# Expert gate and up in sections of 512 inner columns, with the scatter and the gather moved inside the item loop

### What does this kernel compute?

```python
SEQ, D_MODEL, D_FF, N_EXPERTS, TOP_K = 256, 1024, 2816, 8, 2

def swiglu(t, w_gate, w_up, w_down):
    return (jax.nn.silu(t @ w_gate) * (t @ w_up)) @ w_down

def moe_swiglu(xt, router_w, w_gate, w_up, w_down):
    logits = (xt @ router_w).astype(jnp.float32)
    top_logit, top_idx = lax.top_k(logits, TOP_K)
    gates = jax.nn.softmax(top_logit, axis=-1)
    ...
    def expert_block(args):
        xb, e = args
        return swiglu(xb, w_gate[e], w_up[e], w_down[e])
    y_rows = lax.map(expert_block, (x_rows, block_expert)).reshape(P, D)
    return jax.ops.segment_sum(y_rows * row_gate[:, None], row_tok, num_segments=T + 1)[:T]
```

### What does the change do?

Gate and up now run in sections of 512 inner columns (five, and one of 256). A piece of a full section holds 512 rows by 512 columns, so two pieces of gate and then two of up make a section, still 33 pieces of 1 MB per item. The silu, the multiply, the transposes and the split of hm work on a section. The scatter of item i-1 moves into item i's first section: four column blocks after the gate pieces (j = 1), four after the up pieces (j = 3), two blocks to a PSUM bank, and VectorE adds two blocks at a time into hT, after its pieces 5 and 7. A scatter of zeros (memset) stands in for the item before the first, and one scatter follows the loop. The slot turn comes at j = 5, the gather of the next item at the fifth down piece (j = 26). ScalarE and VectorE split piece 2 of the next item ahead of y_hi and y_lo.

The constants and the pieces:

```diff
+SEC = 4 * P
+NSEC = -(-FF // SEC)
+WIDTHS = [min(SEC, FF - SEC * s) for s in range(NSEC)]
+GATE_UP = 2 * (FC // 2)
+GATE_END = [4 * s + 1 if WIDTHS[s] == SEC else 4 * s for s in range(NSEC)]
+UP_END = [4 * s + 3 if WIDTHS[s] == SEC else 4 * s + 1 for s in range(NSEC)]
+TURN_AT = [e for e in GATE_END[1:]] + [GATE_UP + 1]
+ONEHOT_AT, GATHER_AT, SLOTS_AT = GATE_UP - 1, GATE_UP + 4, GATE_END[1]
...
+        def item_pieces(g, u, d):
+            for s, width in enumerate(WIDTHS):
+                for w in (g, u):
+                    for r in range(0, D, SLOT * P // width):
+                        yield cols_piece(w[r:r + SLOT * P // width, :], SEC * s, width), SLOT
```

ScalarE, in its item loop:

```diff
-                    elif j < FFNN - 1:
+                    else:
                         item_high(i + 1, j + PARTS - FFNN)
...
+                    if j == SLOTS_AT:
+                        slots_turned(i)
+                    if j == GATHER_AT:
+                        gathered_high(i + 1)
                 act.wait_ge(S.parts_used, i * FFNN + 2 * FFNN)
                 for z in range(2):
                     act.activation(y_hi[0:CAP, 512 * z:512 * z + 512], ps[0:CAP, 6 + z, :], ACT.Copy,
                                    scale=gslot[0:CAP, :]).then_inc(S.y_hi_ready, 1)
-                item_high(i + 1, PARTS - 1)
-                gathered_high(i + 1)
-                act.wait_ge(S.scat_mm, i * DC + DC)
-                slots_turned(i + 1)
```

VectorE:

```diff
+            def scattered(i, first):
+
+                for k in (first, first + 1):
+                    dve.wait_ge(S.scat_mm, 4 * i + (k + 1))
+                    dve.tensor_tensor(hT[:, 2 * k:2 * k + 2, META:T],
+                                      ps[:, 6 + k % 2, :].rearrange("p (c t) -> p c t", c=2),
+                                      hT[:, 2 * k:2 * k + 2, META:T], ALU.add).then_inc(S.h_item, 1)
+
             with dve.Fori(0, n_items) as i:
                 for j in range(FFNN):
-                    s = j // 2
                     if j + PARTS < FFNN:
                         item_low(i, j + PARTS)
-                    elif j + PARTS == FFNN:
-                        item_low(i + 1, 0)
+                    else:
+                        item_low(i + 1, j + PARTS - FFNN)
+                    if j == 2:
+                        scattered(i, 0)
+                    if j == 4:
+                        scattered(i, 2)
+                    if j == ONEHOT_AT:
                         one_hot(i + 1)
...
-                item_low(i + 1, 1)
-                gathered_low(i + 1)
-                for c in range(DC):
-                    dve.wait_ge(S.scat_mm, DC * i + (c + 1))
-                    dve.tensor_tensor(hT[:, c, META:T], ps[:, c % 4, 0:SEQ], hT[:, c, META:T],
-                                      ALU.add).then_inc(S.h_item, 1)
-                slot_gates(i + 1)
-                item_low(i + 1, 2)
+            for k in (0, 2):
+                scattered(n_items, k)
```

TensorE:

```diff
+            def scatter(i, first):
+
+                if first:
+                    pe.wait_ge(S.h_item, 4 * i + 2)
+                else:
+                    pe.wait_ge(S.y_lo_ready, 2 * i + 2)
+                for k in (first, first + 1):
+                    for half in range(2):
+                        c = 2 * k + half
+                        for part, y in enumerate((y_hi, y_lo)):
+                            ins = mm(ps[:, 6 + k % 2, SEQ * half:SEQ * half + SEQ], y[0:CAP, P * c:P * c + P],
+                                     ohT[0:CAP, :], start=part == 0, stop=part == 1)
+                    ins.then_inc(S.scat_mm, 1)
...
                     ins.then_inc(S.parts_used, 1)
+                    if j == GATE_END[0]:
+                        scatter(it, 0)
+                    if j == UP_END[0]:
+                        scatter(it, 2)
+                    if j in TURN_AT:
...
+                    if j == SLOTS_AT:
+                        pe.wait_ge(S.h_item, 4 * it + 4)
                         turn_slots()
+                    if j == GATHER_AT:
+                        gather(it + 1)
```

More of the change, by code:

```diff
@@ L237, in build @@
         ohT = carve_parts("ohT", SEQ)
-        sgm = carve(2, PIECE)
-        hmTok = carve(2, PIECE)
+        sgm = carve(2, SEC)
+        hmTok = carve(2, SEC)
         hnTok = carve(NT, D)
@@ L284, in ffn_loads @@
                 yield cols_piece(u, s * PIECE, PIECE), SLOT
+            for s in range(FF // PIECE):
+                yield rows_piece(d, s * PIECE), SLOT
+        def item_pieces(g, u, d):
[3 more added lines that the diff above has]
+                        yield cols_piece(w[r:r + SLOT * P // width, :], SEC * s, width), SLOT
             for s in range(FF // PIECE):
@@ L430, in item_loads @@
             def item_loads(i, expert, first, end):
-                pieces = list(ffn_loads(*(A[n][0, expert] for n in ("moe_w_gate", "moe_w_up", "moe_w_down"))))
+                pieces = list(item_pieces(*(A[n][0, expert] for n in ("moe_w_gate", "moe_w_up", "moe_w_down"))))
                 for j in range(first, end):
@@ L802, in gathered_high @@
                     act.activation(xm_hi[:, 4 * half:4 * half + 4, :],
-                                   ps[:, 4 + half, 0:4 * CAP].rearrange("p (c t) -> p c t", c=4),
+                                   ps[:, 2 * half, 0:4 * CAP].rearrange("p (c t) -> p c t", c=4),
                                    ACT.Copy).then_inc(S.xm_hi_ready, 1)
@@ L811, in _ @@
             gathered_high(0)
-            slots_turned(0)
             act.preload_act_table(ACT.Silu)
@@ L817, in _ @@
                 for j in range(FFNN):
-                    s = j // 2
                     if j + PARTS < FFNN:
                         item_high(i, j + PARTS)
-                    elif j < FFNN - 1:
+                    else:
                         item_high(i + 1, j + PARTS - FFNN)
-                    if j % 2 and s < FC // 2:
+                    if j in GATE_END:
+                        s = GATE_END.index(j)
                         act.wait_ge(S.parts_used, i * FFNN + (FFNN + j + 1))
                         if s >= 2:
-                            act.wait_ge(S.mhid_prod, i * (FC // 2) + (s - 1))
-                        act.activation(sgm[0:CAP, s % 2, :], ps[0:CAP, s % 2, 0:PIECE],
+                            act.wait_ge(S.mhid_prod, i * NSEC + (s - 1))
+                        act.activation(sgm[0:CAP, s % 2, 0:WIDTHS[s]], ps[0:CAP, s % 2, 0:WIDTHS[s]],
                                        ACT.Silu).then_inc(S.msilu_ready, 1)
[L830 to L833, removed]
+                    if j in TURN_AT:
+                        s = TURN_AT.index(j)
+                        n = WIDTHS[s] // P
+                        act.wait_ge(S.ht_mm, i * NSEC + (s + 1))
+                        act.activation(hm_hi[:, 4 * s:4 * s + n, :],
+                                       ps[:, 4 + s % 2, 0:n * CAP].rearrange("p (c t) -> p c t", c=n),
                                        ACT.Copy).then_inc(S.hm_hi_ready, 1)
+                    if j == SLOTS_AT:
+                        slots_turned(i)
+                    if j == GATHER_AT:
+                        gathered_high(i + 1)
                 act.wait_ge(S.parts_used, i * FFNN + 2 * FFNN)
@@ L1302, in _ @@
             dve.tensor_copy(tab[:], fsum[:]).then_inc(S.table_ready, 1)
-            dve.tensor_copy(small[:, 10:11], small[:, 9:10]).then_inc(S.h_item, DC)
+            for z in (y_hi, y_lo):
+                dve.memset(z[0:CAP, :].bitcast(F32), 0.0)
+            dve.memset(ohT[0:CAP, :].bitcast(F32), 0.0).then_inc(S.y_lo_ready, 2)
             gathered_low(0)
@@ L1307, in _ @@
             dve.wait_ge(S.table_ready, 1)
-            slot_gates(0)
             n_items = dve.value_load(ntab[0:1, 0:1], min_val=NE, max_val=NE + MAXO)
+            def scattered(i, first):
[4 more added lines that the diff above has]
+                                      hT[:, 2 * k:2 * k + 2, META:T], ALU.add).then_inc(S.h_item, 1)
@@ L1310, in _ @@
             with dve.Fori(0, n_items) as i:
                 for j in range(FFNN):
-                    s = j // 2
                     if j + PARTS < FFNN:
                         item_low(i, j + PARTS)
-                    elif j + PARTS == FFNN:
-                        item_low(i + 1, 0)
-                    if j == FC + 2:
-                        one_hot(i + 1)
-                    if j % 2 and s < FC // 2:
-                        dve.wait_ge(S.msilu_ready, i * (FC // 2) + (s + 1))
-                        dve.tensor_tensor(hmTok[0:CAP, s % 2, :], ps[0:CAP, 2 + s % 2, 0:PIECE], sgm[0:CAP, s % 2, :],
-                                          ALU.mult).then_inc(S.mhid_prod, 1)
@@ new lines, in _ @@
+                    if j == 2:
[3 more added lines that the diff above has]
+                    if j == ONEHOT_AT:
+                        one_hot(i + 1)
+                    if j in UP_END:
+                        s = UP_END.index(j)
+                        w = WIDTHS[s]
```

(68 more changed lines are left out.)

### Where does the old version spend its time?

How to read it: one execution, slowest core, us unless ns; L and a number is a source line. 1 busy time by engine, 2 the same in 40 slices (tenths; PEclk the granted TensorE clock), 3 DMA queues, 4 the chain that set the end, 5 groups by cost and what they waited for, 6 DMA issues and landing times.

```text
span 1653.9 us, 27643 instructions
## 1 busy us (share of the span) xinstructions
PE 1546.4 (94%) x11077; PEld 1381.2 (84%) x11077; DVE 1082.8 (65%) x1273; ACT 845.9 (51%) x910; POOL 49.5 (3%) x43
## 2 busy tenths in 40 slices
PE   6998779899998998779899999999999999999998
PEld 5997547799998987547798897988979899798996
DVE  4554442454534565442388888888888888888887
ACT  3442221343433443221277676676767767677675
POOL 1013000000000004000000000000000000000000
PEclk9997756999999998856899999999999999999999
DMA  7530000655426430000798998989989899898993
GB/s 241 162 107 0 1 1 1 220 166 176 177 77 182 140 128 0 2 0 1 229 291 313 349 376 297 348 325 348 380 294 351 323 348 383 290 354 318 348 387 123
DMA packets 273982, 353.89 MB, mean 214 GB/s; under 512 B 6936, under 2 KB 247920, under 8 KB 273792
## 3 DMA queue, kind: packets, MB, share of 16 engines
q1 hardware_dynamic: 272096, 352.65, 63.5%
q10 hardware_dynamic: 1568, 0.34, 0.1%
q0 software_dynamic: 256, 0.01, 0.0%
HBM read 351.92 MB, written 1.05 MB: 213 GB/s over the span
## 4 chain that ended last, share of the span: by engine, by line
PE 87%; DVE 8%; ACT 2%; issue 2%; DMA 1%; DVEq 0%; SPq 0%; ACTq 0%
PE ps L1711 65%; PE ps L1354 5%; PE ps L1435 3%; PE ps L1638 2%; PE ps L1640 1%; PE ps L1399 1%; PE ps L1876 1%; PE ps L1660 1%; DVE w_lo L1149 1%; PE ps L1444 1%; DVE hnT L865 1%; PE ps L1652 1%; DVE arena L1116 1%; PE ps L1889 1%; ACT wp_hi L560 1%
## 5 line engine op out<-in xcount | busy, mean ns | idle before, releaser
L1149 DVE TENSOR_TENSOR w_lo<-ring_small,w_hi 128x2048 fp32r<-128x2048 f32 x191 | 437.5, 2291 | 123.7 <-ACT w_hi L709 119.0
L709 ACT ACTIVATE w_hi<-ring_small 128x2048 fp32r<-128x2048 f32 x191 | 365.9, 1917 | 187.2 <-PE ps L1711 187.2
L1711 PE MATMUL ps<-w_hi,xm_hi 128*96 128x256 f32 x1408 | 400.6, 285 | 1.3 <-DVE hT L1337 1.3
L1711 PE MATMUL ps<-w_hi,xm_lo 128*96 128x256 f32 x1408 | 394.9, 281 | 0.0
L1711 PE MATMUL ps<-w_lo,xm_hi 128*96 128x256 f32 x1408 | 393.4, 279 | 0.0
L1149 DVE TENSOR_TENSOR w_lo<-arena,w_hi 128x2048 fp32r<-128x2048 f32 x109 | 249.9, 2293 | 49.5 <-ACT w_hi L709 45.4
L709 ACT ACTIVATE w_hi<-arena 128x2048 fp32r<-128x2048 f32 x109 | 209.6, 1923 | 98.1 <-PE ps L1711 98.1
L1711 PEld LDWEIGHTS ps<-w_hi,xm_hi 128*96 128x96 f32 x1408 | 228.4, 162 | 2.9 <-issue 2.9
L1711 PEld LDWEIGHTS ps<-w_hi,xm_lo 128*96 128x96 f32 x1408 | 228.7, 162 | 0.0
L1711 PEld LDWEIGHTS ps<-w_lo,xm_hi 128*96 128x96 f32 x1408 | 227.9, 162 | 0.0
L1711 PE MATMUL ps<-w_hi,hm_hi 128*96 128x512 f32 x352 | 139.3, 396 | 0.0
(11 more groups left out here) (261 smaller groups left out, 2341.2 us busy)
## 6 DMA issues: line engine op xcount, KB each, us to landing
ring_small<-in_moe_w_gate SPq DMA_DIRECT2D x58, 1024.0 KB, 9.0
ring_small<-in_moe_w_up SPq DMA_DIRECT2D x57, 1024.0 KB, 9.3
ring_small<-in_moe_w_down SPq DMA_DIRECT2D x48, 1024.0 KB, 7.6
arena<-in_moe_w_down SPq DMA_DIRECT2D x40, 1024.0 KB, 8.8
arena<-in_moe_w_up SPq DMA_DIRECT2D x32, 1024.0 KB, 9.9
arena<-in_moe_w_gate SPq DMA_DIRECT2D x32, 1024.0 KB, 9.6
ring_small<-in_w_in SPq DMA_DIRECT2D x24, 1024.0 KB, 5.6
ring_small<-in_ffn_w_gate SPq DMA_DIRECT2D x11, 1024.0 KB, 5.5
```

Of the source, the lines that this page charges most:

```text
L709: act.activation(w_hi[:, g % PARTS, :], slot(slot_no), ACT.Copy).then_inc(S.hi_ready, 1)
L1149: dve.tensor_tensor(w_lo[:, g % PARTS, :], slot(slot_no), w_hi[:, g % PARTS, :], ALU.subtract).then_inc(S.lo_ready, 1)
L1711: ins = mm(out, lhs[a], rhs[b], start=first and k == 0, stop=last and k == 2)
```

### How fast was the old version?

| what | value |
|---|---|
| time, median of 3 (range) | 1651.95 us (1650.84 to 1656.86) |
| profiled execution: span | 1653.9 us |
| TensorE busy (PE) | 94% of the span |
| VectorE busy (DVE) | 65% |
| ScalarE busy (ACT) | 51% |
| DMA queue of the weights (q1) | 352.65 MB, 63.5% of 16 engines |
| chain that ended last | TensorE 87%, VectorE 8%, ScalarE 2% |

### Did it help?

Change in run time: +5.6%.

The changed kernel takes 1750.83 us, median of four runs (1743.38 to 1756.39); the kernel before takes 1654.4 us, median of its four runs. The ratio is 1.0563, interval 1.0511 to 1.0614: 5.6% slower, outside the forecast range.

A forecast was written before the change was run, and what follows sets the result against it. TensorE was taken to bound the expert phase; each item costs 6.3 - 2.4 = 3.9 us more, 31 us over eight, plus some 2 us for the last scatter: 1684 us, range 1662 to 1700.

The forecast's parts named there:

- The saving: Expert phase, per item: 480 narrow products become 240 wide ones, 1.2 us; waits at the turn and slowed scatter, 1.2 us.
- the waits at the item's turn: Between items: waits of 0.68 us in the scatter and 0.17 us before the first gate product; with the slowed scatter, 1.2 us.
- a late y_lo: First section: y_lo stands behind one more weight piece, 5.9 us against TensorE's 5.5 us to fill; costs 0.4 us.
- The distances from product to product: TensorE, expert phase: products of 256 columns start about every 0.115 us, of 512 every 0.225 to 0.23 us, back to back.
- The two waits on the adds: First section: VectorE's adds into hT stand behind pieces 5 and 7; TensorE waits 3.2 us, then 2.7 us before the slot turn.
- The bound that was named: Expert phase: TensorE bounds; ScalarE takes 1.9 and VectorE 2.29 us per weight piece against TensorE's 2.77 us.
- What it adds are three waits in the first section: First section of each item: late y_lo 0.4 us, adds behind piece 5 3.2 us, adds behind piece 7 2.7 us.
- the case that the two waits on the adds hide: First section: if VectorE reaches its adds early enough, the kernel ends near 1637 us; faster by over 0.5% given 0.07.
- the last scatter: After the loop: the last scatter, now two rounds after it, adds some 2 us.

### Why the prediction missed: right on the late adds, short by a wait and by the clock

Slower was forecast, 1684 us in a range of 1662 to 1700; it is 1750.8.

**The main cause.** Three new waits of TensorE in each of the eight items (an item is one expert's 33 weight pieces): 2.8 us ahead of the second half of the scatter and 2.4 us ahead of the slot turn, both for VectorE's adds into hT, and 2.1 us ahead of the transposes of the last full section; 58 us in all by the trace (22.0 + 19.4 + 16.8), and with them stretches of TensorE at half clock (1.2 GHz in place of 2.4) behind most of the waits, some 36 us. With the adds put ahead of two weight pieces and these transposes put a piece later, and nothing else altered (both edits), the changed kernel takes 1650.4 us, 100 us less, and its trace has neither the waits nor the stretches. With the waits kept but filled with products that nobody reads, it takes 1714.6 us: the clock's share alone, 36 us. The traces agree: from the last write of hnT, the experts' input, to the end the changed kernel takes 95 us more than the kernel with both edits; 58 are the waits, 37 remain, and the sums of (1 - granted clock) differ by 36. The rest of the 100 us lies ahead of the experts.

Seven items, from the first y_lo (the low part of an expert's output, written by VectorE at the end of an item) of the first item to the first of the last, in each trace (y_lo's last start, less 0.7 us between the two of a pair, less its first start, by seven):

| kernel | us per item | its waits | what is left over 99.9 + waits | lost clock per item |
|---|---|---|---|---|
| before | 102.1 | | | 0.0 |
| changed | 111.7 | 7.3 | 4.5 | 4.2 |
| adds ahead | 102.4 | 2.1 | 0.4 | 0.4 |
| transposes later | 108.7 | 5.2 | 3.6 | 3.7 |
| both | 99.9 | | | 0.0 |
| waits filled | 107.9 | 7.3, filled | 0.7 | 0.1 |

The last column is the sum of (1 - granted clock) over the seven items, by seven. It accounts for what is left, but for the filled kernel, where the extra products overrun a little.

**What was right.** The saving: narrow products joined to wide ones and the waits at the item's turn gone were put at 2.4 us per item, less 0.4 us for a late y_lo. With the three waits out, an item is 102.1 - 99.9 = 2.2 us shorter, and y_lo holds up TensorE's weight loads by 0.6 us in the trace. The distances from product to product were taken a little short, 0.115 us for 256 columns and 0.225 to 0.23 for 512; the starts in the timeline of the kernel before are 0.118 and 0.231 us apart, which leaves the saving of some 5 ns for each wide product as it was. The two waits on the adds were found from the order of the instructions: an add stands in VectorE's order behind a weight piece whose rounding needs TensorE's products from two pieces before, so the adds were late whatever the engine had free. They were put at 3.2 and 2.7 us and measure 2.8 and 2.4; two wide adds take 1.28 us, not 1.48, and from the start of the piece's rounding to the adds it is 4.16 us (963.72 to 967.88), where the sum had 4.4. The bound that was named, TensorE's products at their pace with the feed in reserve, held too: putting the adds first brought no wait on weights.

**What failed, first.** The prediction put all the new waits into the first section, "What it adds are three waits in the first section", and those of the later sections at nothing; there is one in the last section as well, on the multiply of section 4. In sections 0 to 3 the transposes of one section come after two gate pieces of the next, 5.5 us for VectorE to finish its multiply. The last section is 256 wide and has a single gate piece, 2.8 us, and the multiply stands behind the rounding and subtraction of one more piece. 2.1 us by eight are 17 us; with these transposes one piece later the wait is gone and the kernel took 1723.7 us instead of 1750.8; 17 of these 27 us are the wait itself.

**What failed, second, and cost most.** The sum counted each wait as the time in which TensorE stands still and put the clock at nothing, as if it stayed at 1.00 as in the rows of the kernel before. But there the waits were 0.68 and 0.17 us per item, and nothing in those rows said how the clock takes waits of 2 to 3 us, three times in 112 us. Behind most of them it falls to half for some 3.4 us, in which a wide product starts every 0.43 us in place of 0.23. The rows to ask for were elsewhere in the same trace: ahead of the experts the granted clock of the kernel before was 0.66 between 805 and 820 us, a stretch with TensorE busy for 10.9 of 15 us. The Trainium skill, page "TensorE: Matmul & The Clock Gate", section "What's actually happening", tells the clock as throttled by default and released by activity; these runs agree, with 29.4 us of lost clock in seven items where the waits stand idle and 0.7 where they are filled.

**The start of the loop.** The prediction put no term on the first item. From hnT's last write to the first y_lo it takes 125.7 us in the kernel with both edits, 115.7 before. In that stretch lie the gather of the next item (3.5 us) and a scatter of zeros (some 2 us), which the kernel before does not have there, y_lo's later place behind one more piece (some 3 us) and about 2 us of memsets on VectorE; they were not tried one by one. So the kernel with both edits comes to 1650.4 us, where the prediction named 1637 for the case that the two waits on the adds hide.

**The sum of the miss.** Of the 67 us between 1684 and 1750.8, the wait on the multiply is 17, the clock some 36 and the start of the loop about 8 (10, less the 2 set down for the last scatter, as the two traces are equally long behind the last y_lo); the smaller waits on the adds and the larger saving take off some 7. About 13 us remain; they are near the 11 us by which the profiled execution reached the experts later, but no trace shows what the other executions lost there.

### What carries over to other kernels?

When work is moved into a loop's body, write down for each engine what stands ahead of it in that engine's order and what that waits for in turn: 1.28 us of adds cost 2.8 us here because they stood behind a weight piece, and nothing when put one piece earlier. Check the short last section by itself. And price a new wait of TensorE at more than its length: here the seven microseconds of waits in an item brought four more through the clock, and a saving of 2.2 us per item could not pay for that. What the clock gives back when one wait goes is no fixed share: without the 2.1 us wait 25.8 of the 29.4 us of lost clock stayed, without the other two waits 2.8.

### What did the runs show of the hardware that was not expected?

The clock's answer to waits isn't additive. With all three waits, it fell behind the 2.1 us wait in every one of the last seven items; with the other two waits gone, that same wait left the clock at 1.00 in six of seven; with the 2.1 us wait gone, the other two brought nine stretches in seven items, six of them twice as long (3.4 us of lost clock each in place of 1.7). The mean clock of one kernel also differs between executions (0.914 to 0.928 for the adds put ahead, times 1681 to 1662 us), so single runs of such a kernel spread by 1%. Why a given wait trips the clock in one item and not in the next was not settled.
